# Encoder layer on eight cores: order and grouping of the first transfers, weights cast by column halves, and the place of the fold table's load

## What was changed

The constants are now loaded by SyncE ahead of everything. The first two blocks are loaded in halves, and all transfers down to the third block are issued without waiting for one another, in the order x0, w_v, x1, w_k, x2; w_q follows when w_v has been cast. The host lays each weight out as two column halves of 256; VectorE casts the first half and ScalarE the second, except w_q, of which VectorE casts both. An item of q or k then waits for the half that holds its columns only. The first two v items are computed by halves, both first halves ahead of both second halves. The items of v are spread otherwise among those of q and k. The fold table `cwf` is loaded when attention's outputs are done, ahead of the two transfers that bring `upper` back.

```diff
-ITEMS = (_vt(0) + _tb("k", 0) + _tb("q", 0) + _mixed(_vt(4), _tb("k", 1), _tb("q", 1))
-         + [("mk", 0, 0), ("mv", 0, 0), ("mk", 0, 2), ("mv", 1, 0)] + _mixed(_vt(8), _tb("k", 2), _tb("q", 2))
-         + _mixed(_tb("q", 3)[:3], _tb("k", 3)[:3], _vt(12, 3)) + [("q", 3, 3), ("k", 3, 3), ("k", 4, 0), ("v", 15, 0), ("k", 4, 2)]
-         + _vt(16, 2))
+_K1, _Q1, _K2, _Q2, _K3, _Q3 = _tb("k", 1), _tb("q", 1), _tb("k", 2), _tb("q", 2), _tb("k", 3), _tb("q", 3)
+ITEMS = (_vt(0) + _tb("k", 0)[:3] + _vt(4, 1) + _tb("k", 0)[3:] + _vt(5, 1) + _tb("q", 0)[:2] + _vt(6, 1) + _tb("q", 0)[2:] + _vt(7, 1)
+         + _mixed(_K1, _Q1, _vt(8)) + [("mk", 0, 0), ("mv", 0, 0), ("mk", 0, 2), ("mv", 1, 0)]
+         + _mixed(_K2[:2], _Q2[:2], _vt(12, 2)) + _mixed(_K2[2:], _Q2[2:]) + _mixed(_Q3[:2], _K3[:2], _vt(14, 2))
+         + _mixed(_Q3[2:], _K3[2:], [("k", 4, 0), ("k", 4, 2)]) + _vt(16, 2))
 NORMED = [i for i, it in enumerate(ITEMS) if it[0] in ("k", "q", "mk")]
...
-SUMS_AFTER = {0: 1, 5: 2, 9: 3, 13: 4, 17: 5, 21: 6, 24: 7, 26: 8, 28: 9, 31: 10, 34: 11, 37: 12, 40: 13, 43: 14, 46: 15, 49: 16}
+SUMS_AFTER = {0: 1, 4: 2, 8: 3, 12: 4, 15: 5, 19: 6, 22: 7, 25: 8, 28: 9, 31: 10, 34: 11, 37: 12, 40: 13, 43: 14, 46: 15, 49: 16}
 SQ_AFTER = {3: 2, 7: 3, 10: 4, **{i: n + 1 for i, n in SUMS_AFTER.items() if 4 <= n < NBLK - 1}}
-CAST_AFTER = {1: 1, 6: 2}
+CAST_AFTER = {1: 1, 7: 2}
 WU_AFTER, QZ_AFTER = (34, 41), 53
...
     memt_d = dram("memT", [128, 2048], F32)
-    wqkv_d = dram("w_qkv", [3, 128, 8, 512], F32)
+    wqkv_d = dram("w_qkv", [3, 2, 128, 8, 256], F32)
     wu_d = dram("w_u", [128, 8, 512], F32)
...
         WORDER = ((2, 0), (1, 1), (0, 0))
-        wst = [regf(o, 4096).rearrange("p (k c) -> p k c", k=8) for o in (W0 + 22528, QT_OFF)]
+        wst = [[regf(o + 4096 * h, 2048).rearrange("p (k c) -> p k c", k=8) for h in range(2)] for o in (W0 + 22528, QT_OFF)]
...
         d_x = [sem("d_x%d" % i) for i in range(3)]
-        d_xa = sem("d_xa")
+        d_xa = [sem("d_xa%d" % i) for i in range(2)]
         d_wa, d_wb = [sem("d_wa%d" % i) for i in range(3)], [sem("d_wb%d" % i) for i in range(3)]
...
         def sync_prog(e):
-            def load_wa(n):
+            def load_w(n):
                 wi, stage = WORDER[n]
-                e.dma_start(out=wst[stage][:, 0:4, :], in_=wqkv_d[wi][:, 0:4, :]).then_inc(d_wa[wi], 16)
-
-            def load_wb(n):
-                wi, stage = WORDER[n]
-                e.dma_start(out=wst[stage][:, 4:8, :], in_=wqkv_d[wi][:, 4:8, :]).then_inc(d_wb[wi], 16)
+                e.dma_start(out=wst[stage][0], in_=wqkv_d[wi, 0]).then_inc(d_wa[wi], 16)
+                e.dma_start(out=wst[stage][1], in_=wqkv_d[wi, 1]).then_inc(d_wb[wi], 16)
+
+            def load_halves(n):
+                e.dma_start(out=xb[n][:, 0:1024], in_=xt_d[n][:, 0:1024]).then_inc(d_xa[n], 16)
+                e.dma_start(out=xb[n][:, 1024:2048], in_=xt_d[n][:, 1024:2048]).then_inc(d_x[n], 16)
             def load_block(n):
                 src = memt_d if n == MEM_BLK else xt_d[h_block(n)]
                 e.dma_start(out=xb[n % 3], in_=src).then_inc(d_x[n % 3], 16)
-            wv, wk, wq = (w for w, _ in WORDER)
-            e.dma_start(out=xb[0][:, 0:1024], in_=xt_d[0][:, 0:1024]).then_inc(d_xa, 16)
-            e.dma_start(out=xb[0][:, 1024:2048], in_=xt_d[0][:, 1024:2048]).then_inc(d_x[0], 16)
-            e.wait_ge(d_xa, 16)
-            load_wa(0)
-            e.wait_ge(d_x[0], 16)
-            load_wb(0)
-            e.wait_ge(d_wa[wv], 16)
-            load_block(1)
-            e.wait_ge(d_wb[wv], 16)
-            load_wa(1)
-            e.wait_ge(d_x[1], 16)
-            load_wb(1)
-            e.wait_ge(d_wa[wk], 16)
+            e.dma_start(out=cst[:], in_=cst_d).then_inc(d_cst, 16)
+            e.dma_start(out=vec[:], in_=vecs_d).then_inc(d_cst, 16)
+            load_halves(0)
+            load_w(0)
+            load_halves(1)
+            load_w(1)
             load_block(2)
-            e.wait_ge(d_wb[wk], 16)
             e.wait_ge(v_cw, 1)
             e.wait_ge(a_cw, 1)
-            load_wa(2)
-            e.wait_ge(d_x[2], 16)
-            load_wb(2)
-            e.wait_ge(d_wa[wq], 16)
+            load_w(2)
             for n in range(3, NBLK):
...
                     e.dma_start(out=xsc_d[i + 32 * c2].rearrange("a j e -> (a j) e"), in_=Xr[i % 4][c2 * 64:(c2 + 1) * 64, :]).then_inc(d_xo[i % 4], 16)
+            e.wait_ge(p_o, 64)
+            e.dma_start(out=cwf, in_=cwf_d).then_inc(d_cwf, 16)
             for s in range(4):
                 e.wait_ge(d_xo[s], 32 * 8)
             e.wait_ge(p_u, 32)
             for a in range(2):
                 e.dma_start(out=upper[a * 64:(a + 1) * 64], in_=xsc_d[:, a].rearrange("c (k j) e -> c k (j e)", k=8)).then_inc(d_xt, 16)
-            e.wait_ge(p_o, 64)
-            e.dma_start(out=cwf, in_=cwf_d).then_inc(d_cwf, 16)
             def load_x(tb):
...
-            e.wait_ge(v_cw, 3)
-            e.wait_ge(a_cw, 3)
+            e.wait_ge(v_cw, 4)
             e.dma_start(out=wkv, in_=wview(w_mem_kv)).then_inc(d_wkv, 16)
...
                 out = ps[7][:, (n % 2) * 256:(n % 2) * 256 + 256]
-                if n == 0:
-                    e.wait_ge(a_sq, 1)
+                if n < 2:
+                    e.wait_ge(a_sq, 2 * n + 1)
                 else:
-                    e.wait_ge(a_sq, n + 2)
+                    e.wait_ge(a_sq, n + 3)
                 if n >= 1:
                     e.wait_ge(a_ln, n)
                 for k in range(8):
-                    if n == 0 and k == 4:
-                        e.wait_ge(a_sq, 2)
+                    if n < 2 and k == 4:
+                        e.wait_ge(a_sq, 2 * n + 2)
                     ins = e.matmul(out, lhsT=ones, rhs=sq[n % 2][:, k * 256:(k + 1) * 256], start=(k == 0), stop=(k == 7))
...
+            def wait_weights(kind, half):
+                if kind == "q":
+                    e.wait_ge(v_cw, 3 + half)
+                else:
+                    e.wait_ge((v_cw, a_cw)[half], "vk".index(kind) + 1)
+
+
+            def project_half(i, half):
+                wait_weights("v", half)
+                cols = slice(256 * half, 256 * half + 256)
+                for k in range(8):
+                    if i == 0 and half == 0:
+                        e.wait_ge(v_h, k + 1)
+                    ins = e.matmul(ps[i][:, cols], lhsT=h_rows(k, 2 * i, 2), rhs=wqkv[2][:, k, cols], start=(k == 0), stop=(k == 7))
+                if half == 1:
+                    ins.then_inc(p_it, 1)
+
             def project(i):
                 kind, a, b = it = ITEMS[i]
                 out = ps[i % 5][:]
                 if i >= 5:
                     e.wait_ge(v_it, i - 4)
-                if i > 0:
-                    e.wait_ge(v_h, 8 * blocks_needed(it))
+                e.wait_ge(v_h, 8 * blocks_needed(it))
                 if kind in ("mk", "mv"):
                     e.wait_ge(d_wkv, 16)
                 else:
-                    n = "vkq".index(kind) + 1
-                    e.wait_ge(v_cw, n)
-                    if i > 0:
-                        e.wait_ge(a_cw, n)
+                    wait_weights(kind, 0 if kind == "v" or b < 2 else 1)
+                    if kind == "v":
+                        wait_weights(kind, 1)
                 if is_pair(it):
...
                 for k in range(8):
-                    if i == 0:
-                        e.wait_ge(v_h, k + 1)
-                        if k == 4:
-                            e.wait_ge(a_cw, 1)
                     if kind == "v":
...
             token_sums(0)
+            project_half(0, 0)
+            project_half(1, 0)
             for i in range(len(ITEMS)):
-                project(i)
+                if i < 2:
+                    project_half(i, 1)
+                else:
+                    project(i)
                 if i - 1 in UNIT:
...
             def token_squares(n):
-                if n == 0:
-                    e.wait_ge(d_xa, 16)
-                    e.activation(out=sq[0][:, 0:1024], in_=xb[0][:, 0:1024], func=AF.Square).then_inc(a_sq, 1)
-                    e.wait_ge(d_x[0], 16)
-                    e.activation(out=sq[0][:, 1024:2048], in_=xb[0][:, 1024:2048], func=AF.Square).then_inc(a_sq, 1)
+                if n < 2:
+                    e.wait_ge(d_xa[n], 16)
+                    e.activation(out=sq[n][:, 0:1024], in_=xb[n][:, 0:1024], func=AF.Square).then_inc(a_sq, 1)
+                    e.wait_ge(d_x[n], 16)
+                    e.activation(out=sq[n][:, 1024:2048], in_=xb[n][:, 1024:2048], func=AF.Square).then_inc(a_sq, 1)
                     return
...
                 e.wait_ge(d_wb[wi], 16)
-                e.activation(out=wqkv[wi][:, 4:8, :], in_=wst[stage][:, 4:8, :], func=AF.Copy).then_inc(a_cw, 1)
+                e.activation(out=wqkv[wi][:, :, 256:512], in_=wst[stage][1], func=AF.Copy).then_inc(a_cw, 1)
...
-            e.dma_start(out=cst[:], in_=cst_d).then_inc(d_cst, 16)
```

(12 more changed lines are left out.)

## The program it belongs to

```python
h = rmsnorm(x, norm1_g)
z = h @ w_in            # q, k, v (512 each) | u (512) | memory q (512) | three gates (1024 each)
y_na  = neighbourhood_attention_2d(rmsnorm(q), rmsnorm(k), v, na_rpb) @ w_na_o   # 8 heads x 64
y_f   = fourier_mix(u) @ w_f                                                     # 2-D DFT
y_mem = memory_cross_attention(rmsnorm(mq), rmsnorm(km), vm) @ w_mem_o           # 4 heads x 128
x = x + (sig(g_na) * y_na + sig(g_f) * y_f + sig(g_mem) * y_mem) @ w_out
x = x + square(relu(rmsnorm(x, norm2_g) @ w_ff1)) @ w_ff2
```

## The kernel as it stood

| what | value |
|---|---|
| time, median of three | 1130.29 us (1129.93 to 1205.52) |
| profiled execution: its time | 1130.55 us |
| profiled execution: span of the slowest core | 1129.0 us (cores 1121.5 to 1129.0) |
| TensorE (PE) busy | 1084.9 us, 96% |
| VectorE (DVE) busy | 580.9 us, 51% |
| ScalarE (ACT) busy | 543.6 us, 48% |
| chain that ended last | PE 85%, DMA 6%, DVE 3%, ACT 3%, issue 2% |

### One profiled run, no edit

One profiled execution on the slowest core, in us unless ns is written; L12 is line 12 of the kernel. 1 busy time (PEld: TensorE's weight loads), 2 busy tenths in 40 slices (PEclk: granted clock), 3 DMA queues, 4 the chain that ended last, 5 costly groups with the idle time before them and its releaser, 6 DMA issues.

```text
span 1129.0 us, 18532 instructions; the slowest of 8 cores (1121.5 to 1129.0 us)
## 1 busy us (share of the span) xinstructions
PE 1084.9 (96%) x5850; PEld 530.0 (47%) x5850; DVE 580.9 (51%) x1002; ACT 543.6 (48%) x969; POOL 39.6 (4%) x56
## 2 busy tenths in 40 slices
PE   3899999999998999999999999999999999999998
PEld 1345456666544544444444444444444444444443
DVE  2577977777665544444444464616170707070707
ACT  3688879889697322222222346151506060606060
POOL 0000010000230000000000000000000000000000
PEclk9999999999998999999999999999999999999999
DMA  8956531251292942212100730040404040404007
GB/s 235 250 154 218 182 80 36 61 97 35 47 191 57 187 75 38 38 38 38 20 19 1 228 71 1 1 75 1 75 1 75 1 75 1 75 1 76 1 4 295
DMA packets 28141, 89.02 MB, mean 79 GB/s; under 512 B 2576, under 2 KB 14992, under 8 KB 21648
## 3 DMA queue, kind: packets, MB, share of 16 engines
q0 software_dynamic: 7072, 36.96, 19.0%
q1 hardware_dynamic: 20688, 50.70, 14.5%
q10 hardware_dynamic: 288, 0.16, 0.1%
HBM read 110.10 MB, written 12.58 MB: 109 GB/s over the span
## 4 chain that ended last, share of the span: by engine, by line
PE 85%; DMA 6%; DVE 3%; ACT 3%; issue 2%; SPq 0%; ACTq 0%; DVEq 0%
PE ps L811 20%; PE ps L799 20%; PE ps L735 15%; PE ps L749 5%; PE ps L776 5%; PE ps L546 4%; PE ps L517 3%; PE ps L572 3%; DMA arena<-wftab 3%; PE ps L746 2%; PE ps L512 2%; PE ps L585 1%; DMA arena<-xT 1%; DMA arena<-w_qkv 1%; DVE arena L1036 1%
## 5 line engine op out<-in xcount | busy, mean ns | idle before, releaser
L1249 DVE TENSOR_TENSOR arena<-ps,arena 128x512 f32<-128x512 f32 x256 | 177.0, 692 | 255.5 <-PE ps L811 220.3
L799 PE MATMUL ps<-arena 128*128 128x512 bf16 x1024 | 222.6, 379 | 0.0
L811 PE MATMUL ps<-arena 128*128 128x512 bf16 x1024 | 222.3, 379 | 0.0
L1009 ACT ACTIVATE arena<-ps 128x512 f32<-128x512 f32 x128 | 76.4, 597 | 242.6 <-PE ps L799 242.2
L735 PE MATMUL ps<-arena 128*128 128x512 bf16 x768 | 181.5, 379 | 0.0
L811 PEld LDWEIGHTS ps<-arena 128*128 128x128 bf16 x1024 | 100.4, 98 | 120.7
L799 PEld LDWEIGHTS ps<-arena 128*128 128x128 bf16 x1024 | 100.0, 98 | 121.0
L975 ACT ACTIVATE arena<-ps,vec 128x512 f32<-128x512 f32 x96 | 66.2, 689 | 179.3 <-PE ps L735 179.3
L1214 DVE TENSOR_TENSOR arena<-arena,ps 128x512 f32<-128x512 f32 x96 | 66.1, 688 | 130.4 <-PE ps L749 91.3
L735 PEld LDWEIGHTS ps<-arena 128*128 128x128 bf16 x768 | 75.1, 98 | 90.4
L918 ACT ACTIVATE arena<-ps 128x512 bf16<-128x512 f32 (+1 forms) x184 | 86.8, 563 | 3.3 <-PE ps L572 2.8
(11 more groups left out here) (118 smaller groups left out, 966.7 us busy)
## 6 DMA issues: line engine op xcount, KB each, us to landing
arena<-xT SPq DMA_DIRECT2D x23, 1024.0 KB, 7.3
arena<-w_ff POOLq DMA_DIRECT2D x16, 1024.0 KB, 12.7
arena<-w_gate POOLq DMA_DIRECT2D x8, 1024.0 KB, 8.7
y<-arena SPq DMA_DIRECT2D x15, 512.0 KB, 2.9
arena<-w_qkv SPq DMA_DIRECT2D x6, 1024.0 KB, 7.2
xscratch<-arena SPq DMA_DIRECT2D x64, 64.0 KB, 2.1
arena<-xscratch SPq DMA_DIRECT2D x2, 2048.0 KB, 25.3
arena<-nabias POOLq DMA_DIRECT2D x4, 832.0 KB, 8.4
```

What stands on the lines that cost most here:

```text
L799: ins = e.matmul(ff_bank(g)[:], lhsT=w1s[s][:, k, fc * 128:(fc + 1) * 128], rhs=h2T[:, k, tb * 512:(tb + 1) * 512], start=(k == 0), stop=( ...
L811: ins = e.matmul(ff_bank(g)[:], lhsT=w2s[s][:, fc, d * 128:(d + 1) * 128], rhs=aTs[s][:, fc, tb * 512:(tb + 1) * 512], start=(fc == 0), st ...
L1009: e.activation(out=t, in_=ff_bank(48 * grp + i)[:], func=AF.Relu).then_inc(a_rl, 1)
L1249: e.tensor_tensor(out=x1[tb][:, d, :], in0=ff_bank(g)[:], in1=x1[tb][:, d, :], op=ALU.add).then_inc(v_f2, 1)
```

## Expected

TensorE was taken to bound the kernel nearly everywhere except the first 50 us and the fold. Terms 5.5 + 2 - 2 + 2.5 = 8 us, less one for finer steps, gave 7 us: 1123 us, range 1117 to 1130 us.

## On the chip

New time over old: 0.9976, so close to no change.

| | before | after |
|---|---|---|
| time, median of the runs | 1130.73 us (11) | 1127.92 us (11) |
| ratio, 95% interval | | 0.9976 (0.9967 to 0.9985) |
| profiled execution: its time | 1130.55 us | 1127.65 us |
| profiled execution: slowest core, and all cores | 1129.0 us (1121.5 to 1129.0) | 1126.1 us (1124.4 to 1126.1) |
| last projection item, start of its last matmul, latest of 8 cores | 157.7 us | 153.1 us |

The change gains 2.8 us between the medians of all runs, or 0.24% by the ratio. In the profiled pair the start alone brings 4.6 us by the end of the projections, and nearly all of it is gone when attention ends.

A forecast was written before the change was run, and what follows sets the result against it.

The forecast's parts named there:

- give part of the lead back; I take off 2 us: Behind 60 us: ScalarE and VectorE, nearly as busy as TensorE, return part of the start's gain, minus 2 us.
- The fold table's 2 to 3 us: At the fold: TensorE's 2.0 us wait for its table goes, with the pause's clock cost 2 to 3 us gained.
- w_k 5.5 us sooner: At the start: unchained transfers bring w_k in at about 23 us instead of 28.76 us, counted as 5.5 us.
- 2 us from w_q: At the 3.1 us wait for w_q's cast, plus 1.3 us of low clock: half counted, 2 us gained.
- 1 us for the finer steps: At the start: a deduction of one us from the 8 us sum for the finer steps there.
- The rate of 320 GB/s: First loads: about 6.3 MB at this full-queue rate last 19.7 us, started at 3 to 4 us.
- nothing but these transfers holds the items of k: At the start: reason given why w_k's 5 to 6 us lie on the path that sets the end.
- The stated way to the other side: At the start: shared engines delay x0 and w_v, first items slip 5 us; near 1134 us, no separate chance given.

## Afterwards

### Why the prediction was wrong

I predicted 1123 us, a gain of 7 us; it was 2.8 us, less than half. The time lay in the range, 1117 to 1130 us, and inside 2%.

**The main cause: the start's lead is lost where the projections hand over to attention.** On the latest core the last projection item starts its last matmul 4.6 us earlier (157.7 to 153.1 us), and the last scores start 0.3 us earlier (294.8 to 294.5 us). In the mean of three executions of each (three with the old start and order, three with the new start and order and the memset where the change has it) the latest core is 5.6 and 1.8 us earlier at these two places. From the last item to the first scores the latest core takes 5.2 us instead of 2.6. Of these 2.6 us, 1.7 are the two copies of the queries on VectorE, 3.07 instead of 1.40 us beside a memset on GpSimd; the other 0.9 is that VectorE, no longer TensorE, comes last there. Behind the 2.57 us pause the clock is 0.83 of full speed for ten microseconds on seven of eight cores, and attention takes 136.1 us instead of 134.5; 1.3 us of that is the clock, since cores with the same pause and no fall took 134.8 us. With one wait of the memset altered, so that it ended before the copies, the copies took 1.40 us, the pause was 0.9 us, the clock stayed at 1.00, and the last scores came 3.1 us earlier than with the same start and the late memset on the same chip. The slowest of the four cores at full clock ended at 1122.7 us, against 1125.6 us for the change as it is on another chip.

My step was that ScalarE and VectorE, nearly as busy as TensorE behind 60 us, "give part of the lead back; I take off 2 us"; it was about 4 us, and at one place, not spread over the stage. It also is no lead given back: it is a fixed price of the new order of the items, in which VectorE's copies start 0.2 us instead of 2.2 us ahead of TensorE's last matmul of the projections. The pause was the same, 2.56 to 2.59 us, on all 24 cores traced with the late memset, early ones and late ones, and 0.46 or 0.47 us on all 24 cores with the old order, although the earliest of these (last token sums at 140.5 us) was ahead of the latest of the others (141.0 us). The prediction has no term for what the new order does at its end.

The Trainium skill, "SBUF — State Buffer", section "Who interferes with whom", says that a VectorE copy in a mode with two ports and a GpSimd instruction share one pair of ports, which is locked for a whole instruction, so that the second blocks. By that rule the copy behind the memset would last up to 1.82 us longer, the memset's time; the traces agree, with 1.67 us more when the memset starts between the copies and 0.70 us more when it starts 0.97 us ahead of them. Which mode the copies run in, no trace says.

**The fold table's 2 to 3 us were not there.** I took the wait of 2.0 us for the table, and what the pause costs in clock, as 2.5 us on the path. With the table alone loaded early, the kernel before took 1.0003 (0.9988 to 1.0018) of its time: the wait until VectorE had stored the first fold's result grew from 0.9 to 2.9 us. Two waits stood in a row with nearly one end, and I counted the first without asking what would end the idle time next. Behind a core's last scores the second fold started 54.7 us later on seven of the eight cores of before and on all of the change, and 55.4 us later on the slowest core of before: 0.7 us there is the most that the late table can have cost. That 3% of the chain ran through the table's transfer was no evidence, since the chain names the last releaser and not how close the next one is.

**The size of the lead was nearly right, its reason was not.** I expected w_k 5.5 us sooner and 2 us from w_q, less 1 us for the finer steps: 6.5 us, where 4.6 us (the profiled pair) and 5.6 us (three executions of each) were measured. w_k's second half was ready to be cast at 27.0 us instead of 29.1 us on the latest core, 2.1 us, and the first k item of the latest core started 0.5 us earlier (34.6 to 34.2 us). Two things were wrong. The rate of 320 GB/s is not there from 3 to 4 us on: up to 7.5 us the core moved 0.50 MB, less than the 0.91 MB of the chained transfers, and x0, which now shares its start with w_v, was ready for squaring at 9.8 us instead of 8.1 on the slowest core. And "nothing but these transfers holds the items of k" was false: ahead of k stand the v items of the second block, which waited 3.8 us for its scaling, and on the slowest core they ran at a clock of 0.83. Most of the lead of 4.6 us thus comes about behind the first k item. With order, halves and casts of the change but the transfers chained as before, the latest core's last token sums were at 143.7 us, against 145.8 us before and 141.0 us with the joint issue; single executions differ there by 1.0 us with the old start and by up to 1.4 us with the new one, so both parts have a share of it and its size is only roughly known. The wait of 3.1 us for w_q's cast and the low clock at 40 to 50 us did go.

**What is left of the gain is a narrower field of cores.** On a chip where both dies ran alike, the fastest core went from 1122.2 to 1123.5 us, the middle one from 1125.5 to 1124.6 us and the slowest from 1128.0 to 1125.8 us. The metric is the slowest. I had argued from one core alone. At the last scores, over the same three executions of each, the latest core is 1.8 us earlier and the middle one 0.2 us later. The start of the last token sums spreads over 5.1 us among the cores before and 2.7 us after, on a second chip over 6.4 us with the transfers chained and 4.1 us with the joint issue, and on a third over 4.9 and 6.4 us with the old start and 3.0 and 4.3 us with the new one. I read it so: in a chain each landing starts the next transfer, and a core that falls behind in one falls behind in all; that reading was not tested by itself. The slowest cores of the profiled pair end 2.9 us apart, although their last scores start together at 294.5 us: 0.7 us are there when the second fold starts, as said, and the other 2.2 us lie behind it, where the granted clock from 345 to 375 us is 0.89 on the slowest core of before and 1.00 on that of the change:

```profile
345.00:375.00 30.00, 25.78 (x222) 15.24 (x222) 19.82 (x44) 19.43 (x43) 2.03 (x3) 0.89 0.30 83
```

```profile
345.00:375.00 30.00, 25.03 (x230) 15.66 (x233) 20.34 (x46) 20.43 (x43) 2.03 (x3) 1.00 0.34 86
```

From the second fold to the end the two cores of before at 0.89 take 779.1 and 779.8 us, its other six, at 0.94 or 1.00, 777.2 to 778.9 us, and the four of the change at 1.00 776.8 to 777.3 us. This clock differs from core to core in either kernel, from 0.89 to 1.00 before and from 0.94 to 1.00 after, and what sets it was not tried; so the pair's last 2.2 us say little of the change.

The stated way to the other side, that transfers issued together delay the first items, was partly real: x0 came 1.7 us later. It was small beside the rest.

### What to carry to other kernels

A wait that a profile shows is worth only the difference to what would end the idle time next: before counting it, look up when the other operands and the other engines are ready. When the order of the work changes, follow every engine to the next handover and ask how much it still has to do there, what it releases, and beside which other engine's instruction that lands; a pause of one length on early and late cores alike comes from the order and not from a lead. A memset or copy that waits for "everything" can often wait for the last reader of its own buffer. With several cores, read the start on all of them, since a change can help the slowest while the fastest loses.

### What the runs showed of the hardware

- Two VectorE copies of 64x2048 bf16 within SBUF take 1.40 us, and 3.07 us when a GpSimd memset of 1.82 us starts between them; with the memset 0.97 us ahead, 2.10 us. VectorE's scalar-tensor-tensor from PSUM took 0.75 us with a memset beside it for 0.46 us and without.
- A TensorE pause of 2.56 to 2.59 us, in which it had nothing to do but wait, was followed by a granted clock of 0.83 to 0.87 over ten microseconds on 20 of 24 cores, a stretch that thus holds time at the lower level of 1.2 GHz, and by 1.00 on the other four; one of 0.90 us at the same place by 1.00 on all 16. The fall cost 1.3 to 1.6 us of attention's 134.8 us.
- Transfers of 0.5 and 1 MB issued together did not reach their rate at once: 14 to 218 GB/s in the slices from 4.5 to 9 us on the slowest core, and above 300 GB/s in most slices from 9 to 40.5 us. SyncE was still issuing meanwhile, 3 MB by 5.7 us and 7 MB by 9.4 us, and the issue of the second half of w_v alone took 2.33 us.
